# When adaLN steps run inside an expert loop, and when the weight ring goes on: steps from token 2 every 8 instead of 4 every 9, and a gate at 58 tokens instead of 60

## The chip, the cores and the metric

One Trainium2 chip, 8 cores, each running the same program on its own 32 of the 256 frames (with the frames that its convolution reaches back to). The time of a run is the device time of the slowest of the eight cores, in microseconds.

## What is computed

Two layers; in each, a modulation vector comes from the conditioning vector, a gated mixer is added to x, and then a product-key expert mixer (PEER) is added:

```python
for l in range(DEPTH):                                   # DEPTH = 2
    mod = silu(c) @ ada_w[l] + ada_b[l]                  # six vectors of 1024: sh1, sc1, g1, sh2, sc2, g2
    h = rmsnorm(x, norm1_g[l]) * (1 + sc1) + sh1
    za, zb, zp, zg = split(h @ w_in[l] + b_in[l])        # 1024 x 5120
    conv_out = silu(layernorm(causal_conv31(za * sigmoid(zb)))) @ w_conv_out[l]
    y = gate_a * conv_out + gate_b * pool_out            # gates = sigmoid(zg)
    x = x + g1 * (y @ w_out[l] + b_out[l])
    h = rmsnorm(x, norm2_g[l]) * (1 + sc2) + sh2
    # 8 heads, top 16 of 128 x 128 keys: 128 experts for each token
    act = gelu(einsum("thkd,td->thk", peer_u[expert], h))
    x = x + g2 * einsum("thk,thkd->td", softmax(scores) * act, peer_v[expert])
out = rmsnorm(x, final_g)
```

## The kernel before, in words

It is written engine by engine, each with its own fixed order of instructions and explicit semaphores.

**Two streams of data.** All dense weights come through a ring of 14 slots (`RING`), in chunks of 128 x 2048 floats, 1024 KB. SyncE (SP) issues them in the order `STREAM`, 124 in all; the load of chunk n waits until chunk n - 14 has been used (`w_mm` counts matmul chunks, `dve_used` the adaLN chunks). The experts come by indirect gathers that GpSimd (POOL) issues: one for each token, 128 rows of 8 KB (u and v of an expert side by side), 1024 KB too, into one of five buffers (`GBUF`). Layer 0 has 62 tokens on each core, layer 1 has 32.

**The expert loop.** Token i goes through: gather landed and `broadcast(i)` done (TensorE, L998, h of the token on all partitions); DVE's product and sum (L816); ScalarE's gelu and gate (L544, L549); TensorE's V matmuls (L1016), which raise `v_mm`. POOL may issue the gather for token i + 5 when V of token i is done. TensorE does `broadcast(i + 1)`, then an `ada_sum` if one stands at i, then V of token i.

**adaLN inside the loop.** A modulation vector is 1 x 1024 times 1024 x 1024: four ring chunks. DVE multiplies and accumulates one chunk in an `ada_step` (two instructions, L577 or L580). When the four are through, TensorE sums over partitions in `ada_sum` (L863, 8 matmuls) and DVE takes the result in `take_mod` (L589). In layer 0's loop six vectors are done so: G2 of layer 0, and SH1, SC1, SH2, G1, SC2 of layer 1. `ADA_FIRST + j * ADA_APART` is the token at which vector j begins, with a step at every second token, the sum at +8 and the take at +9. Each `ada_step` frees a ring slot, and so lets SP issue a chunk. Layer 1's loop has one vector, its own G2, from token `ADA_FIRST`.

**The gate.** Behind the adaLN chunks of layer 1 the stream has its GLU0 and GLU1 (8 chunks) and then ZP and all the rest. The first eight are let into the ring as slots come free in the loop. Ahead of the ninth, SP waits for `v_mm`:

```python
if n == PLACE[(1, "w", GLU0, 0)] + PREFETCH:     # PREFETCH = 8
    sp.wait_ge(v_mm, TOKENS[0] - 2)              # TOKENS[0] = 62
```

From that point six slots are free at once; later ones come free only as layer 1's first matmuls (L883, `project`) use GLU0. Those come after the last token: the sum is transposed (L898), added to x (L829, L833), normed (L607, L853, L613), modulated (L631).

Of the kernel before, what the change touches and what calls it, by code (L numbers as in the profile page):

```python
# [94 lines left out]
def build(nc, x, vectors, mask_in, inv_in, weights, experts, out):  # L95
    ctx = ExitStack()
    with ctx:
# [3 lines left out]
        def sem(name):  # L101
            return ctx.enter_context(nc.semaphore(name))
# [132 lines left out]
        v_mm = sem("v_mm")  # L235
# [49 lines left out]
        TOKENS = [WIN - p0 for p0 in PEER0]  # L285
# [14 lines left out]


        ADA_BETWEEN = ([(0, G2)] + [(1, v) for v in MOD_ORDER[:-1]], [(1, G2)])
        ADA_FIRST, ADA_APART, ADA_EVERY = 4, 9, 2
        ADA_STEP, ADA_SUM, ADA_TAKE = ([{} for _ in range(DEPTH)] for _ in range(3))
        for l in range(DEPTH):
            for j, (la, v) in enumerate(ADA_BETWEEN[l]):
# [8 lines left out]
        @block.sync  # L315
        def _(sp):
            sp.dma_start(vecs[:, :], vectors[:, :]).then_inc(inputs_in, 16)
            sp.dma_start(x_t[:, :, :], x[:, :, :]).then_inc(inputs_in, 16)
            sp.dma_start(mask[:, :], mask_in[:, :]).then_inc(inputs_in, 16)
            sp.dma_start(inv[:, :, :], inv_in[:, :, :]).then_inc(inputs_in, 16)  # L320
            for n, chunk in enumerate(STREAM):
                if n >= RING:

                    old = STREAM[n - RING]
                    if old[1] == "ada":
                        sp.wait_ge(dve_used, DVE_ORDER[old] + 1)
                    elif old[1] == "pool":
                        sp.wait_ge(pool_mm, old[0] + 1)
                    elif old[1] == "keys":
                        sp.wait_ge(score_mm, 2 * (old[0] + 1))  # L330
                    else:
                        sp.wait_ge(w_mm, W_ORDER[old] + 1)
                if n == PLACE[(1, "w", GLU0, 0)] + PREFETCH:

                    sp.wait_ge(v_mm, TOKENS[0] - 2)
                sp.dma_start(ring[:, n % RING, :], weights[n]).then_inc(ring_full[n % RING], 16)
            sp.wait_ge(fin_ready, 1)
            sp.dma_start(out[:, :, :], fin).then_inc(out_done, 16)
            sp.wait_ge(out_done, 16)
# [217 lines left out]
        def _(dve):  # L557
# [7 lines left out]
            def ada_step(chunk):  # L565

                l, _, v, i = chunk
                a = l * N_MOD + MOD_ORDER.index(v)
                acc = ada_acc[:, a % 2, :]
                wait_chunk(dve, chunk)  # L570
                for half in range(2):
                    k, w = 2 * i + half, ring[:, chunk_slot(chunk), half * D:(half + 1) * D]
                    if k == 0:
                        if a >= 2:

                            dve.wait_ge(ada_mm, a - 1)
                        last = dve.tensor_scalar(acc, w, c_act[:, 0:1], None, ALU.mult)  # L577
                    else:
                        dve.drain()  # L579
                        last = dve.scalar_tensor_tensor(acc, w, c_act[:, k:k + 1], acc, ALU.mult, ALU.add)  # L580
                last.then_inc(dve_used, 1)
# [442 lines left out]
def build_program(nc):  # L1024
    def given(name, shape):
        return nc.dram_tensor(name, shape, F32, kind="ExternalInput").ap()
    args = [given("in_x", [P, KD, WIN]), given("in_vectors", [P, NVEC]), given("in_mask", [P, WIN]),
            given("in_inv", [P, len(WINDOWS), 64]), given("in_weights", [len(STREAM), P, CHUNK]),
            [given(f"in_experts{l}", [EXPERTS, 2 * D]) for l in range(DEPTH)],
            nc.dram_tensor("out_x", [P, KD, OWN], F32, kind="ExternalOutput").ap()]  # L1030
    build(nc, *args)
# [65 lines left out]
```

## Time and profile before

| | |
|---|---|
| time, median of 3 runs | 711.45 us (711.36 to 713.34) |
| profiled execution, slowest core's span | 720.0 us (cores 713.6 to 720.0) |
| TensorE busy | 440.3 us, 61% |
| DVE busy | 382.1 us, 53% |
| ScalarE, GpSimd busy | 132.9 us, 126.5 us |
| moved by DMA | 230.08 MB, mean 320 GB/s |
| of it the ring's queue, the gathers' queue | 131.14 MB, 98.57 MB |

The profile is one execution with the hardware profiler on, read on its slowest core, core 1, unless another is named; its span, 720.0 us, is what the profile has for its own time, and the runs beside it were taken without the profiler. Times in it are microseconds from the core's first instruction. A row of a timeline has start, duration, engine, line of the kernel, operation, output and inputs, the number of instructions merged, and in brackets how long the engine was idle before and what ended that. A row of windows has, for a stretch, the busy time of TensorE, of its weight loads, DVE, ScalarE and GpSimd with counts, the clock granted to TensorE (1.00 is 2.4 GHz, 0.50 is 1.2 GHz), the mean busy share of the core's 16 DMA engines, and GB/s.

### The profile page before, as it was taken

The page shows a single profiled execution, that of the slowest core. Times are in us where ns is not written, and L with a number is a line of the kernel's source. Part 1 is how long each engine was busy: PE and PEld are TensorE (multiplying, and loading weights), DVE is VectorE, ACT ScalarE, POOL GpSimd, SP SyncE. Part 2 cuts the span into 40 slices and gives each one's busy share as a digit, 9 for nine tenths or more (in the row PEclk, how much of TensorE's full clock was granted, in tenths as well). Part 3 has the DMA queues.
Part 4 walks back from the last instruction along what each step waited for, and adds up shares of the span by engine and source line. Part 5 has one row for each costly group of instructions (what it writes and reads, how often), then busy time and mean ns, then how long its engine had stood idle before and what let it go on. Part 6 is the DMA issues. An engine that isn't in the chain of part 4 may idle for free.

```text
span 720.0 us, 5898 instructions; the slowest of 8 cores (713.6 to 720.0 us)
## 1 busy us (share of the span) xinstructions
PE 440.3 (61%) x1880; PEld 176.3 (24%) x1880; DVE 382.1 (53%) x665; ACT 132.9 (18%) x436; POOL 126.5 (18%) x149
## 2 busy tenths in 40 slices
PE   0179994656721455856575666775985543566765
PEld 0133332323311111313121221232333222123221
DVE  3745997363394255554535555755381236474434
ACT  3001125002101111111111111223144101122222
POOL 1000033000002131212222222420012004233230
PEclk9998896668965595777578675977897685557555
DMA  8999999999999999999999999996999998999993
GB/s 255 329 337 335 327 329 326 333 339 332 336 327 335 327 336 333 332 330 337 333 337 336 326 339 335 314 337 212 330 337 346 338 331 239 277 326 337 333 334 147
DMA packets 32350, 230.08 MB, mean 320 GB/s; under 512 B 3776, under 2 KB 4032, under 8 KB 4544
## 3 DMA queue, kind: packets, MB, share of 16 engines
q1 hardware_dynamic: 18576, 131.14, 54.2%
q0 software_dynamic: 13744, 98.57, 42.2%
q8 instruction: 15, 0.25, 0.2%
q14 instruction: 15, 0.12, 0.1%
HBM read 229.56 MB, written 0.13 MB: 319 GB/s over the span
## 4 chain that ended last, share of the span: by engine, by line
DMA 53%; PE 23%; DVE 13%; issue 4%; ACT 3%; DVEq 2%; POOL 1%; SPq 0%; ACTq 0%; POOLq 0%
DMA gather<-in_experts,idx 36%; DMA ring<-in_weights 17%; PE ps L883 14%; PE ps L1016 4%; DVE product L816 3%; DVE ada_acc L580 3%; PE ps L863 2%; PE ps L898 1%; PE ps L998 1%; POOL gather L398 1%; DVEq L579 1%; ACT wz L549 1%; DVE gather L723 1%; ACT acts L544 1%; DVE gather L770 1%
## 5 line engine op out<-in xcount | busy, mean ns | idle before, releaser
L1016 PE MATMUL ps<-gather,wz 128*32 128x256 f32 (+1 forms) x504 | 129.5, 735 | 134.9 <-ACT wz L549 132.0
L816 DVE SCALAR_TENSOR_TENSOR product<-gather,ps 128x1024 f32<-128x1024 f32 x94 | 114.8, 1222 | 179.4 <-DMA gather<-in_experts,idx 157.5
L883 PE MATMUL ps<-ring,gather 128*32 128x256 f32 (+2 forms) x768 | 157.2, 581 | 35.5 <-DMA ring<-in_weights 23.2
L398 POOL DMA_INDIRECT gather<-in_experts,idx x93 | 95.7, 1030 | 412.0 <-PE ps L1016 245.8
L580 DVE SCALAR_TENSOR_TENSOR ada_acc<-ring,c_act,ada_acc 128x1024 f32<-128x1024 f32 x84 | 108.0, 1286 | 10.4 <-DMA ring<-in_weights 3.5
L998 PE MATMUL ps<-h_rows,sel 128*128 128x512 f32 x188 | 97.2, 613 | 1.5 <-ACT sel L532 0.8
L883 PEld LDWEIGHTS ps<-ring,gather 128*32 128x32 f32 (+2 forms) x768 | 54.3, 148 | 125.2 <-issue 98.8
L544 ACT ACTIVATE acts<-dots 128x1 f32<-128x1 f32 x94 | 19.2, 204 | 295.5 <-DVE product L816 292.0
L1016 PEld LDWEIGHTS ps<-gather,wz 128*32 128x32 f32 (+1 forms) x504 | 21.8, 154 | 187.5 <-ACT wz L549 181.9
L998 PEld LDWEIGHTS ps<-h_rows,sel 128*128 128x128 f32 x188 | 40.8, 269 | 100.1 <-issue 66.6
L863 PE MATMUL ps<-ones,ada_acc 128*128 128x1 f32 x192 | 34.4, 309 | 33.6 <-DVE ada_acc L580 33.6
L470 ACT ACTIVATE rows_sb<-ps 128x512 f32<-128x512 f32 (+2 forms) x22 | 12.7, 578 | 179.4 <-PE ps L883 175.4
L863 PEld LDWEIGHTS ps<-ones,ada_acc 128*128 128x128 f32 x192 | 35.6, 280 | 35.3 <-DVE ada_acc L580 34.1
L653 DVE TENSOR_TENSOR product<-gather,vecs 128x992 f32<-128x992 f32 x24 | 30.4, 1306 | 1.0
L532 ACT ACTIVATE sel<-ident 128x128 fp32r<-128x128 f32 x94 | 27.5, 294 | 12.6 <-DVE gate_w L808 12.6
L549 ACT ACTIVATE wz<-acts,gate_w 128x1 f32<-128x1 f32 x94 | 27.9, 297 | 6.5
L656 DVE TENSOR_REDUCE gather<-product 128x32 f32<-128x992 f32 x24 | 27.4, 1181 | 0.9
L366 POOL TENSOR_TENSOR gather<-gather,mask 128x376 f32<-128x376 f32 (+1 forms) x4 | 3.2, 800 | 122.2 <-ACT gather L477 122.2
L853 PE MATMUL ps<-red,mean_w 128*128 128x64 f32 (+2 forms) x18 | 5.5, 399 | 29.4 <-DVE red L607 29.4
L898 PE MATMUL ps<-ident,rows_sb 128*128 128x128 f32 (+1 forms) x84 | 14.7, 301 | 6.4 <-ACT rows_sb L470 4.8
L718 DVE MAX8 top_v<-ps 128x8 f32<-128x128 f32 x12 | 2.8, 286 | 28.6 <-PE ps L956 28.6
L975 PE MATMUL ps<-ident,pick_idx 128*64 128x64 f32 (+1 forms) x8 | 1.7, 316 | 24.5 <-DVE pick_idx L783 24.5
(110 smaller groups left out, 232.7 us busy)
## 6 DMA issues: line engine op xcount, KB each, us to landing
ring<-in_weights SPq DMA_DIRECT2D x124, 1024.0 KB, 33.2
gather<-in_experts,idx POOLq DMA_INDIRECT x93
vecs<-in_vectors SPq DMA_DIRECT2D x1, 400.0 KB, 3.8
x_t<-in_x SPq DMA_DIRECT2D x1, 376.0 KB, 4.4
inv<-in_inv SPq DMA_DIRECT2D x1, 128.0 KB, 6.3
out_x<-gather SPq DMA_DIRECT2D x1, 128.0 KB, 1.7
gather<-in_experts,idx_upper POOLq DMA_INDIRECT x4
mask<-in_mask SPq DMA_DIRECT2D x1, 47.0 KB, 5.0
```

The lines of the kernel that those rows point to most:

```text
L398: pool.indirect_dma_start(gather[rows, n % GBUF, :], None, experts[l][:, :], bass.IndirectOffsetOnAxis(ap=places[:, m:m + 1], axis=0)).the ...
L532: act.activation(sel[:, n % 2, :], ident2[:, m:m + 1].broadcast_to([P, P]), ACT.Copy).then_inc(sel_ready, 1)
L544: act.activation(acts[:, m:m + 1], dots[:, m:m + 1], ACT.Gelu)
L549: act.activation(wz[:, n % NWZ, 63:64], acts[:, m:m + 1], ACT.Copy, scale=gate_w[:, m:m + 1]).then_inc(wz_ready, 1)
L580: last = dve.scalar_tensor_tensor(acc, w, c_act[:, k:k + 1], acc, ALU.mult, ALU.add)
L653: dve.tensor_tensor(taps[b], windows, w.unsqueeze(1).broadcast_to([P, CONV_T, TAPS]), ALU.mult)
L656: dve.tensor_reduce(conv[:, j, t:t + CONV_T], taps[b], axis=AX.X, op=ALU.add)
L816: dve.scalar_tensor_tensor(product[:, 0, :].rearrange("p (b n) -> p b n", b=2), gather[:, n % GBUF, 0:D].rearrange("p (b n) -> p b n", b=2 ...
L863: last = pe.matmul(ps[:, ADA_BANK, v * KD + j:v * KD + j + 1], ada_acc[:, a % 2, j * P:(j + 1) * P], ones[:, 0:1], start=True, stop=True)
L883: last = pe.matmul(ps[part * count:(part + 1) * count, bank, 0:width], src[:, k, at_:at_ + count], ring[:, slot, w:w + width], start=(k == 0),
L998: last = pe.matmul(ps[:, CAST_BANK + 2 * (n % 2) + half, :], sel[:, n % 2, :], h_rows[:, half * 512:(half + 1) * 512], start=True, stop=True)
L1016: last = pe.matmul(ps[q * s:(q + 1) * s, V_BANK, 0:width], wz[:, n % NWZ, 63 - col:63 - col + s], gather[:, n % GBUF, D + q * width:D + (q ...
```

## The change

Two constants of the schedule and the number in SP's wait:

```diff
         ADA_BETWEEN = ([(0, G2)] + [(1, v) for v in MOD_ORDER[:-1]], [(1, G2)])
-        ADA_FIRST, ADA_APART, ADA_EVERY = 4, 9, 2
+        ADA_FIRST, ADA_APART, ADA_EVERY = 2, 8, 2
...
                 if n == PLACE[(1, "w", GLU0, 0)] + PREFETCH:

-                    sp.wait_ge(v_mm, TOKENS[0] - 2)
+                    sp.wait_ge(v_mm, TOKENS[0] - 4)
                 sp.dma_start(ring[:, n % RING, :], weights[n]).then_inc(ring_full[n % RING], 16)
```

In layer 0's loop, vector j's steps stand at tokens 4 + 9j, 6 + 9j, 8 + 9j, 10 + 9j before (the last, for SC2, at 49, 51, 53, 55, its sum at 57, its take at 58), and at 2 + 8j to 8 + 8j now (SC2 at 42, 44, 46, 48, sum at 50, take at 51). In layer 1's loop the steps of G2 move from 4, 6, 8, 10 to 2, 4, 6, 8. SP's queue has the same instructions in the same order.

TensorE at the end of layer 0's loop, before. L998 is the broadcast of a token's h, L1016 the V matmuls, L863 `ada_sum`, L898 the first transposes after the loop; the `x4` are the last two tokens:

```order
L1016 MATMUL ps<-gather,wz 64x512 x2
L998 MATMUL ps<-h_rows,sel 128x512 x2
L863 MATMUL ps<-ones,ada_acc 128x1 x8
L1016 MATMUL ps<-gather,wz 64x512 x2
L998 MATMUL ps<-h_rows,sel 128x512 x2
L1016 MATMUL ps<-gather,wz 64x512 x2
L998 MATMUL ps<-h_rows,sel 128x512 x2
L1016 MATMUL ps<-gather,wz 64x512 x2
L998 MATMUL ps<-h_rows,sel 128x512 x2
L1016 MATMUL ps<-gather,wz 64x512 x4
L898 MATMUL ps<-ident,rows_sb 128x128 x4
```

The sum stands ahead of V of token 57, with five V's behind it. TensorE in the same loop now, around the last sum:

```order
L1016 MATMUL ps<-gather,wz 64x512 x2
L998 MATMUL ps<-h_rows,sel 128x512 x2
L863 MATMUL ps<-ones,ada_acc 128x1 x8
L1016 MATMUL ps<-gather,wz 64x512 x2
L998 MATMUL ps<-h_rows,sel 128x512 x2
```

The neighbours are alike, but the V behind the sum is that of token 50, and twelve V's stand from there to the end of the loop.

DVE at the same place, before: L816 is a token's product, L580 an `ada_step`, L589 the take, L829 the first instruction after the loop:

```order
L580 SCALAR_TENSOR_TENSOR ada_acc<-ring,c_act,ada_acc 128x1024 x2
L816 SCALAR_TENSOR_TENSOR product,dots<-gather,ps 128x1024 x3
L589 TENSOR_TENSOR mod<-ps,vecs 128x8
L816 SCALAR_TENSOR_TENSOR product,dots<-gather,ps 128x1024 x3
L829 TENSOR_TENSOR product<-ps,mod 128x512
```

And now:

```order
L580 SCALAR_TENSOR_TENSOR ada_acc<-ring,c_act,ada_acc 128x1024 x2
L816 SCALAR_TENSOR_TENSOR product,dots<-gather,ps 128x1024 x3
L589 TENSOR_TENSOR mod<-ps,vecs 128x8
L816 SCALAR_TENSOR_TENSOR product,dots<-gather,ps 128x1024 x10
L829 TENSOR_TENSOR product<-ps,mod 128x512
```

The last ten products (tokens 52 to 61) have no adaLN work among them, where it was the last three.

DVE at the start of the loop, before (L808 is the last instruction ahead of the loop, L577 the first half of a vector's first step):

```order
L808 COPY gate_w<-ps 128x64
L816 SCALAR_TENSOR_TENSOR product,dots<-gather,ps 128x1024 x5
L577 TENSOR_SCALAR ada_acc<-ring,c_act 128x1024
L580 SCALAR_TENSOR_TENSOR ada_acc<-ring,c_act,ada_acc 128x1024
L816 SCALAR_TENSOR_TENSOR product,dots<-gather,ps 128x1024 x2
```

And now:

```order
L808 COPY gate_w<-ps 128x64
L816 SCALAR_TENSOR_TENSOR product,dots<-gather,ps 128x1024 x3
L577 TENSOR_SCALAR ada_acc<-ring,c_act 128x1024
L580 SCALAR_TENSOR_TENSOR ada_acc<-ring,c_act,ada_acc 128x1024
L816 SCALAR_TENSOR_TENSOR product,dots<-gather,ps 128x1024 x2
```

The first step, and with it the first ring slot that comes free in the loop, stands behind three products instead of five.

## Rows read from the trace of the kernel before

**Rows 1.** The page's 40 slices of 18 us: DMA busy share in tenths, and GB/s.

```profile
DMA  8999999999999999999999999996999998999993
GB/s 255 329 337 335 327 329 326 333 339 332 336 327 335 327 336 333 332 330 337 333 337 336 326 339 335 314 337 212 330 337 346 338 331 239 277 326 337 333 334 147
```

**Rows 2.** Spans and mean granted clock of the cores.

```profile
core 1: 720.0 us, clock 0.728
core 2: 713.6 us, clock 0.705
...
core 4: 718.7 us, clock 0.697
```

**Rows 3.** Timeline of core 1, end of layer 0's loop and first matmuls of layer 1.

```profile
477.46 1.22 DVE L816 SCALAR_TENSOR_TENSOR product<-gather,ps 128x1024 f32<-128x1024 f32 x1
...
478.02 1.72 PE L1016 MATMUL ps<-gather,wz 128*64 128x512 f32 x4 [2.69 <-issue]
...
480.69 3.41 PE L863 MATMUL ps<-ones,ada_acc 128*128 128x1 f32 x16
...
487.32 1.22 DVE L816 SCALAR_TENSOR_TENSOR product<-gather,ps 128x1024 f32<-128x1024 f32 x1 [3.02 <-PE ps L998]
...
490.65 20.57 SPq L336 DMA_DIRECT2D ring<-in_weights  x10
...
491.37 1.22 DVE L816 SCALAR_TENSOR_TENSOR product<-gather,ps 128x1024 f32<-128x1024 f32 x1 [0.44 <-PE ps L998]
...
501.99 2.83 PE L883 MATMUL ps<-ring,gather 128*64 128x512 f32 x6 [2.25 <-DVE gather L631]
```

**Rows 4.** Windows of 2 us on core 1.

```profile
486.00:488.00 2.00, 2.00 (x6) 0.72 (x6) 0.68 (x1) 0.00 (x0) 0.00 (x0) 0.50 0.54 221
488.00:490.00 2.00, 2.00 (x10) 0.49 (x6) 0.85 (x3) 0.70 (x3) 0.00 (x0) 0.86 0.05 20
...
492.00:494.00 2.00, 1.40 (x8) 0.20 (x4) 0.60 (x2) 0.50 (x2) 0.00 (x0) 1.00 0.58 156
```

**Rows 5.** One window, 486 to 494 us: of the eight cores' rows those of cores 1, 2, 4.

```profile
486.00:494.00 8.00, 7.03 (x22) 1.91 (x22) 3.69 (x6) 1.70 (x7) 0.00 (x0) 0.84 0.30 101
...
486.00:494.00 8.00, 4.16 (x12) 1.21 (x12) 1.44 (x4) 2.73 (x6) 0.00 (x0) 0.67 0.99 384
...
486.00:494.00 8.00, 4.71 (x18) 1.55 (x18) 2.46 (x4) 2.92 (x8) 0.00 (x0) 0.96 0.94 309
```

**Rows 6.** Timeline of core 2, end of layer 0's loop.

```profile
475.62 1.22 DVE L816 SCALAR_TENSOR_TENSOR product<-gather,ps 128x1024 f32<-128x1024 f32 x1
...
481.68 1.22 DVE L816 SCALAR_TENSOR_TENSOR product<-gather,ps 128x1024 f32<-128x1024 f32 x1 [1.50 <-DMA gather<-in_experts,idx]
...
488.34 1.22 DVE L816 SCALAR_TENSOR_TENSOR product<-gather,ps 128x1024 f32<-128x1024 f32 x1 [2.13 <-DMA gather<-in_experts,idx]
...
484.75 33.50 SPq L336 DMA_DIRECT2D ring<-in_weights  x14
...
483.56 1.08 PE L1016 MATMUL ps<-gather,wz 128*64 128x512 f32 x4 [0.68 <-ACT wz L549]
```

**Rows 7.** Timeline of core 1, matmuls of layer 1 (OUT, last of Q1).

```profile
558.32 1.07 PE L883 MATMUL ps<-ring,gather 128*32 128x256 f32 x16 [1.88 <-DMA ring<-in_weights]
...
589.87 1.07 PE L883 MATMUL ps<-ring,gather 128*32 128x256 f32 x16 [1.77 <-DMA ring<-in_weights]
```

**Rows 8.** Windows of core 3, start of layer 0's loop.

```profile
252.00:255.00 3.00, 2.46 (x9) 0.76 (x7) 1.48 (x3) 0.70 (x3) 0.94 (x1) 0.70 0.41 164
...
240.00:262.00 22.00, 12.98 (x33) 3.78 (x32) 10.26 (x15) 4.18 (x18) 4.82 (x6) 0.66 0.90 289
```

**Rows 9.** Timeline of core 1, products of tokens 1 and 2 in layer 0.

```profile
243.04 1.22 DVE L816 SCALAR_TENSOR_TENSOR product<-gather,ps 128x1024 f32<-128x1024 f32 x1 [5.35 <-DMA gather<-in_experts,idx]
...
248.10 1.22 DVE L816 SCALAR_TENSOR_TENSOR product<-gather,ps 128x1024 f32<-128x1024 f32 x1 [3.83 <-DMA gather<-in_experts,idx]
```

**Rows 10.** Window of core 4, end of layer 0's loop, gathers alone.

```profile
450.00:486.00 36.00, 28.65 (x102) 12.31 (x100) 23.33 (x32) 7.61 (x34) 12.16 (x10) 0.83 0.95 300
```

## Prediction

> **What bounds the kernel now.** I began with the 40 slices of the page. The row for the DMA engines reads 9 nearly everywhere and GB/s stays near 335; only the first slice, the 28th (486 to 504 us, 212 GB/s), the 34th and 35th and the last fall off [rows 1]. So the kernel is bound by bytes: 1024 KB, which is 1.05 MB, takes 3.13 us at 335 GB/s, for a ring chunk and a token's gather alike. What can be won is time in which the engines have nothing to move. Then the cores: the slowest has 720.0 us, core 4 has 718.7, core 2 has 713.6 [rows 2]. The runs shown have a median of 711.45 us, 8.5 us under the profiled span; I carry a difference over in microseconds.
>
> Of the four dips, the change acts on the 28th slice, the end of layer 0's expert loop. Core 1 in order of time [rows 3]: the product of token 57 runs at 477.46 and V of token 56 at 478.02; then TensorE does `ada_sum` for SC2 (3.41 us at a granted clock of half, 1.2 GHz), so V of token 57 waits for it, product 59 waits 3.02 us for TensorE, and the gate in SP's queue (60 tokens done) opens only at 490.65. The gathers, though, had landed: in windows of 2 us the DMA share is 0.54, 0.05, and 0.58 again in 492 to 494 [rows 4]. The gathers end near 487.1 and the ring's data starts near 492.8. Over 486 to 494 the idle part is 0.70 x 8 = 5.6 us on core 1, but 0.1 us on core 2 and 0.5 us on core 4; the eight shares lie between these ends and give 21.3 us in all, 2.7 us as a mean [rows 5]. Core 2 shows the same place with TensorE at 2.4 GHz: product 59 at 481.68, its V from 483.56 for 1.08 us, the gate at 484.75, product 61 at 488.34 as its data lands, no gap [rows 6].
>
> Is idle DMA time there paid for in full? In layer 1 matmuls of OUT wait for a ring chunk at 558.32 and the last chunk of Q1 is waited for at 589.87 [rows 7]; between, the slices read 9 [rows 1]. The 30 chunks behind the gate up to that one take 30 x 3.13 = 94 us, and 492.8 + 94 = 587, close to it. So a ring that starts 1 us sooner brings the second layer's expert indices 1 us sooner, as long as it doesn't run full or dry.
>
> **The change part by part.**
>
> *The gate at 58.* The ring has 8 chunks of GLU in place, and six more slots are free when the gate opens. With the gate at 58, the event is V of token 57. On core 2, V is done 2.96 us after its product starts (481.68 to 483.56 + 1.08 [rows 6]); product 57 started at 475.62, so the gate would open at 478.6 and data flow 2 us later (490.65 to 492.8 [rows 3, 4]), at 480.6, while gathers go on to about 488: 7 us of overlap. On core 1, with `ada_sum` gone from there, V of 57 follows V of 56 and a broadcast at half clock, done near 483, data at 485, 2 us before the gathers end at 487.1. I take 4.5 us as the middle, nearer core 1, since most cores look like it.
>
> The overlap costs something. When gathers meet a ring backlog, they slow down: at the start of the loop the products of tokens 1 and 2 wait 5.35 and 3.83 us for their data and stand 5.06 us apart [rows 9], against 3.13 us alone. Taken at an even share, an overlap of x us puts the last product x us after the gathers' own end. From product 61 to the first GLU matmul is 10.6 us (491.37 to 501.99), the four matmuls of a chunk take 1.9 us (2.83 us for six [rows 3]), and the next ring data comes 2 us later: 14.5 us. Six chunks last 18.8 us after the gathers' own end. The new gap is thus x + 14.5 - 18.8 = x - 4.3: nothing at x = 2, 0.2 us at 4.5, 2.7 us at 7. With core 2's longer way (12.0 us where core 1 has 10.6) 4.1 us is the upper bound; I take 0.7 us. So this part brings 2.7 - 0.7 = 2.0 us on the mean core and 5.6 - 0.7 = 4.9 us on core 1, but costs core 4 about 0.2 us and at worst 3.6.
>
> The Trainium skill ("DMA: Bandwidth & Descriptors", section "Queues, rings and completion order") says that each DMA engine goes round its queues packet by packet, so two queues with work each get a turn. By that rule the overlap is always shared, and rival 1 is what it would do here.
>
> *Six vectors at 2 + 8j instead of 4 + 9j.* The count of DVE steps (24), of `ada_sum` (6) and of ring chunks (18 before the gate) is unchanged; SP's queue keeps its order. What moves: SC2's sum goes from token 57 to token 50, its take from 58 to 51, the last DVE step (2.65 us) from token 55 to 48. The last tokens have nothing beside them; that is the 3.41 us that I have used above and is not counted again. The first step frees a ring slot at token 2 rather than token 4. In before, the ring is full there, and only gathers move: core 3 has a share of 0.41 in 252 to 255, and 0.90 over 240 to 262, 2.2 us idle [rows 8]. The eight cores lose 0 to 2.2 us there, 0.7 as a mean; about 0.4 of it should go. Token 2's step needs a chunk that was loaded long before, so it waits for nothing.
>
> The price: ring chunks are used up sooner (the last before the gate is released at token 36, not 42), so for six more tokens, 19 us, gathers run alone. In 450 to 486, where they do so already, core 4 has a share of 0.95 [rows 10], the best core 1.00; at 2% that is 0.4 us lost, with bounds of 0 and 1.0.
>
> *Layer 1.* G2's four steps come at tokens 2 to 8 instead of 4 to 10. DVE waits for gathers between its products; a step of 2.7 us without cover would cost that once. Four gathers are in flight beside it: nothing.
>
> **Sum.** For the mean core 2.0 + 0.4 - 0.4 = 2.0 us. The time is that of the slowest core, and the gap is what spreads them (core 1 slowest with 5.6, core 2 fastest with 0.1), so evening it out is worth a little more: 0.5 us. 720.0 - 2.5 = 717.5 in the profile, and 711.45 - 2.5 = 709.0 us. A change under 0.3% (2.1 us) can't be told from none by this measurement.
>
> **The rivals.**
> 1. *Overlap decides; slower.* If TensorE is prompt on all cores, the gate opens 7 us before the gathers end everywhere. The last gathers land 7 us late, GLU starts late, and the ring runs full for up to 4.1 us. It decides where x - 4.3 is above the gap that the core has now, as on cores 2 and 4 [rows 5]. Core 4 at 718.7 + 3.6 = 722.3 would then be the slowest: 711.45 + 2.3 = 713.8. For it: two cores are prompt now. Against: the ramp of the ring's data is slow, and core 2's last product shows no delay from the ring that started before it. Chance 0.17.
> 2. *The slowest core is one without the gap; no change.* Core 4 has 718.7 us with 0.5 us idle at the gate; if such a core sets the time, only 720.0 - 718.7 = 1.3 us are there: 710.2 us, or 711.4 where it gives that back. The change then doesn't do what it does on the others. Chance 0.28.
> 3. *All of it.* No new gap, and the start of the loop mended too: 5.6 + 0.4 = 6.0 us, 705.5 us. Against: some core is always late. Chance 0.17.
> 4. The forecast, 1.5 to 4 us less, chance 0.38.
>
> **How the numbers follow.** Faster by over 0.3%: rival 3 (0.17), most of the forecast's range (0.30), a little of rival 2 (0.03), 0.50. Slower: most of rival 1, 0.16. The rest, 0.34, is within 0.3%. The likeliest case gives 709.0; the range reaches down to rival 3, 705.5, and up short of rival 1's worst, to 713.0. The likeliest one's own range is 707.4 to 710.
>
> **What would show it.** In the changed kernel's profile: (a) the gate opens right after V of token 57, and the 28th slice rises from 212 to above 290 GB/s; (b) no core has under 0.8 share between its last gather and the first GLU matmul; (c) the last products wait for gathers, not for TensorE, and stand 4 us and more apart, with the last product no earlier than before; (d) if rival 1 holds, the share falls off 20 us after the gate instead; (e) first layer-1 gather 2 to 5 us earlier on cores like core 1; (f) no window of 3 us under 0.8 near 252 us. The prediction is wrong if gathers alone run below 0.95 share for the longer stretch, or if the second layer's chain turns out to be bound by compute, so that a fuller ring brings nothing.

## The result, and the profile after

| kernel | median | runs |
|---|---|---|
| before | 711.27 us | 7 (709.46 to 713.34) |
| changed | 713.83 us | 7 (712.76 to 715.67) |

The ratio is 1.0042, 95% interval 1.0027 to 1.0058: the change costs 2.6 to 3.0 us. In a later series the same two kernels gave 1.0066 (1.0043 to 1.0089). The forecast was 709.0 us, 2.5 us faster, with a range up to 713.0; it was wrong in sign. What came is rival 1, in place and sign.

The profiled spans say the opposite of the times and can't be used for the comparison: this profile's slowest core has 710.8 us, that of before 720.0 [rows 2]. The profile of before ran at 0.9 to 1.6% fewer GB/s than all later ones (334.8 as the mean of the cores in 18 to 216 us, against 337.9 to 340.2), in stretches that the change doesn't touch. So I compare idle time inside each profile, not spans. The 40 slices of the changed kernel on core 4, its slowest, DMA share in tenths and GB/s:

```profile
DMA  8999999999999999999999999999699999999994
GB/s 265 337 341 341 337 340 337 342 343 336 345 343 337 343 339 332 335 343 339 335 338 330 341 342 290 327 345 338 224 337 335 346 343 235 284 331 337 336 342 138
```

Against [rows 1], the dip at the end of layer 0's loop has not gone. It is nearly as deep (224 GB/s, where it was 212) and stands one slice later. Spans of three cores of the changed kernel:

```profile
core 1: 709.4 us, clock 0.708
core 2: 706.1 us, clock 0.721
...
core 4: 710.8 us, clock 0.686
```

The changed kernel's core 1 in order of time (start, duration, engine, line, operation, tiles, idle time before and what ended it), from the product of token 57 to the first GLU matmuls, to be read beside [rows 3]:

```profile
469.21 1.22 DVE L816 SCALAR_TENSOR_TENSOR product<-gather,ps 128x1024 f32<-128x1024 f32 x1 [2.22 <-DMA gather<-in_experts,idx]
472.30 1.22 DVE L816 SCALAR_TENSOR_TENSOR product<-gather,ps 128x1024 f32<-128x1024 f32 x1 [1.86 <-DMA gather<-in_experts,idx]
476.21 1.22 DVE L816 SCALAR_TENSOR_TENSOR product<-gather,ps 128x1024 f32<-128x1024 f32 x1 [2.68 <-DMA gather<-in_experts,idx]
480.83 1.22 DVE L816 SCALAR_TENSOR_TENSOR product<-gather,ps 128x1024 f32<-128x1024 f32 x1 [3.39 <-DMA gather<-in_experts,idx]
486.89 1.22 DVE L816 SCALAR_TENSOR_TENSOR product<-gather,ps 128x1024 f32<-128x1024 f32 x1 [4.83 <-DMA gather<-in_experts,idx]
...
472.28 45.80 SPq L336 DMA_DIRECT2D ring<-in_weights  x15
...
498.85 11.26 PE L883 MATMUL ps<-ring,gather 128*64 128x512 f32 x40 [2.24 <-DVE gather L631]
...
502.56 7.90 SPq L336 DMA_DIRECT2D ring<-in_weights  x5
```

The gate opens at 472.28, 3.1 us after product 57 starts, prompt as step (a) said. No product waits for TensorE any more; all wait for gathers, and these slow down as the ring's data comes in: 3.1, 3.9, 4.6, 6.1 us from one to the next. The first GLU matmul is at 498.85, and the next ring load that a used chunk sets free is issued at 502.56. Windows of 1 us on that core, with DMA share and GB/s as the last two numbers, show what that leaves idle:

```profile
495.00:496.00 1.00, 0.08 (x1) 0.09 (x1) 0.93 (x2) 0.00 (x0) 0.00 (x0) 0.50 0.98 410
496.00:497.00 1.00, 0.61 (x2) 0.42 (x2) 0.01 (x1) 0.34 (x2) 0.00 (x0) 0.50 0.60 254
497.00:498.00 1.00, 0.00 (x0) 0.00 (x0) 0.93 (x2) 1.00 (x1) 0.00 (x0) 0.50 0.20 82
...
502.00:503.00 1.00, 1.00 (x4) 0.26 (x2) 0.00 (x0) 0.00 (x0) 0.00 (x0) 0.50 0.00 0
503.00:504.00 1.00, 1.00 (x6) 0.35 (x4) 0.00 (x0) 0.00 (x0) 0.00 (x0) 0.59 0.58 33
...
505.00:506.00 1.00, 1.00 (x6) 0.31 (x4) 0.00 (x0) 0.00 (x0) 0.00 (x0) 1.00 0.38 66
506.00:507.00 1.00, 1.00 (x8) 0.39 (x6) 0.00 (x0) 0.00 (x0) 0.00 (x0) 1.00 1.00 393
```

The last gather landed by 486.89, when its product starts, and the ring is full at about 496.6; until 506 hardly a byte moves. In [rows 4] most of the idle stretch lay *ahead* of the gate, for want of permission; now it lies some 24 us behind, for want of a free slot. One window over the whole place, 480 to 512 us, of cores 1, 4 and 6 of the changed kernel:

```profile
480.00:512.00 32.00, 18.33 (x66) 6.30 (x68) 8.11 (x18) 7.03 (x16) 0.26 (x1) 0.68 0.76 254
...
480.00:512.00 32.00, 18.46 (x62) 6.51 (x64) 8.11 (x18) 6.86 (x16) 0.00 (x0) 0.65 0.84 284
...
480.00:512.00 32.00, 21.32 (x74) 7.46 (x76) 10.05 (x23) 6.53 (x14) 0.68 (x1) 0.65 0.88 310
```

That is 7.7 us idle on core 1, 5.1 on core 4, 3.8 on core 6, the least of all eight; before, the same window had 5.8, 0.6 and 1.3. Every core now has a gap.

### The profile page after: what moved, and what is told of

Its sections match the earlier page's. It is cut to its first block, busy times and chain, and to the rows that moved or that the text cites. A ratio compares the mean times of both kernels' runs of the same rounds, so it can differ in the third digit from the quotient of the medians.

```text
span 710.8 us, 5898 instructions; the slowest of 8 cores (702.8 to 710.8 us)
## 1 busy us (share of the span) xinstructions
PE 457.3 (64%) x1880; PEld 184.6 (26%) x1880; DVE 381.0 (54%) x665; ACT 132.4 (19%) x436; POOL 125.0 (18%) x149
## 4 chain that ended last, share of the span: by engine, by line
DMA 47%; PE 28%; DVE 13%; issue 4%; ACT 3%; DVEq 2%; POOL 1%; SPq 0%; ACTq 0%; POOLq 0%
DMA gather<-in_experts,idx 33%; PE ps L883 17%; DMA ring<-in_weights 11%; PE ps L1016 5%; DVE ada_acc L580 3%; PE ps L863 3%; DVE product L816 2%; DMA gather<-in_experts,idx_upper 2%; DMA gather<-in_experts,idx_single 2%; PE ps L898 1%; POOL gather L398 1%; PE ps L998 1%; DVE gather L723 1%; ACT wz L549 1%; DVEq L815 1%
## 5 line engine op out<-in xcount | busy, mean ns | idle before, releaser
L1016 PE MATMUL ps<-gather,wz 128*32 128x256 f32 (+1 forms) x504 | 131.9, 748 | 127.3 <-ACT wz L549 127.2
L816 DVE SCALAR_TENSOR_TENSOR product<-gather,ps 128x1024 f32<-128x1024 f32 x94 | 114.8, 1221 | 176.1 <-DMA gather<-in_experts,idx 157.5
L883 PE MATMUL ps<-ring,gather 128*32 128x256 f32 (+2 forms) x768 | 165.2, 614 | 19.7 <-DMA ring<-in_weights 5.8
L580 DVE SCALAR_TENSOR_TENSOR ada_acc<-ring,c_act,ada_acc 128x1024 f32<-128x1024 f32 x84 | 108.0, 1285 | 10.2 <-DMA ring<-in_weights 3.1
L998 PE MATMUL ps<-h_rows,sel 128*128 128x512 f32 x188 | 98.5, 620 | 1.5 <-ACT sel L532 0.8
L883 PEld LDWEIGHTS ps<-ring,gather 128*32 128x32 f32 (+2 forms) x768 | 57.0, 154 | 113.5 <-issue 91.4
L544 ACT ACTIVATE acts<-dots 128x1 f32<-128x1 f32 x94 | 19.1, 203 | 293.7 <-DVE product L816 293.7
L1016 PEld LDWEIGHTS ps<-gather,wz 128*32 128x32 f32 (+1 forms) x504 | 22.1, 156 | 180.3 <-ACT wz L549 177.6
L998 PEld LDWEIGHTS ps<-h_rows,sel 128*128 128x128 f32 x188 | 41.4, 273 | 101.4 <-issue 69.4
L863 PE MATMUL ps<-ones,ada_acc 128*128 128x1 f32 x192 | 37.4, 325 | 33.4 <-DVE ada_acc L580 33.4
L863 PEld LDWEIGHTS ps<-ones,ada_acc 128*128 128x128 f32 x192 | 38.8, 302 | 35.1 <-DVE ada_acc L580 33.9
L470 ACT ACTIVATE rows_sb<-ps 128x512 f32<-128x512 f32 (+2 forms) x22 | 12.7, 578 | 180.5 <-PE ps L883 175.0
L898 PE MATMUL ps<-ident,rows_sb 128*128 128x128 f32 (+1 forms) x84 | 15.6, 315 | 6.4 <-ACT rows_sb L470 4.8
```

The costliest lines, as they stand in the source:

```text
L816: dve.scalar_tensor_tensor(product[:, 0, :].rearrange("p (b n) -> p b n", b=2), gather[:, n % GBUF, 0:D].rearrange("p (b n) -> p b n", b=2 ...
L863: last = pe.matmul(ps[:, ADA_BANK, v * KD + j:v * KD + j + 1], ada_acc[:, a % 2, j * P:(j + 1) * P], ones[:, 0:1], start=True, stop=True)
L883: last = pe.matmul(ps[part * count:(part + 1) * count, bank, 0:width], src[:, k, at_:at_ + count], ring[:, slot, w:w + width], start=(k == 0),
L898: last = pe.transpose(dst, rows_sb[0:rows, n % 2, j * P:(j + 1) * P], ident[0:rows, 0:rows])
L998: last = pe.matmul(ps[:, CAST_BANK + 2 * (n % 2) + half, :], sel[:, n % 2, :], h_rows[:, half * 512:(half + 1) * 512], start=True, stop=True)
L1016: last = pe.matmul(ps[q * s:(q + 1) * s, V_BANK, 0:width], wz[:, n % NWZ, 63 - col:63 - col + s], gather[:, n % GBUF, D + q * width:D + (q ...
```

## The experiments

Each was timed beside runs of the kernel before on its chip. "Idle" is (1 - DMA share) x 72 us over 440 to 512 us, the mean of the eight cores of the kernel's own profile; shares have two digits, so 0.7 us is one unit on one core and 0.1 in a mean.

| kernel | steps | gate | PREFETCH | idle | ratio (95%) |
|---|---|---|---|---|---|
| before, first profile | 4 + 9j | 60 | 8 | 3.3 | 1 |
| before again | 4 + 9j | 60 | 8 | 2.1 | 0.9998 (0.9983 to 1.0012) |
| changed, first series | 2 + 8j | 58 | 8 | 5.9 | 1.0042 (1.0027 to 1.0058) |
| changed again | 2 + 8j | 58 | 8 | 6.0 | 1.0066 (1.0043 to 1.0089) |
| gate alone | 4 + 9j | 58 | 8 | 4.9 | 1.0019 (1.0000 to 1.0039) |
| schedule alone | 2 + 8j | 60 | 8 | 1.0 | 0.9988 (0.9971 to 1.0005) |
| gate 59 | 2 + 8j | 59 | 8 | 3.3 | 1.0014 (0.9997 to 1.0030) |
| gate 54 | 2 + 8j | 54 | 8 | 17 (to 580 us) | 1.0231 (1.0201 to 1.0261) |
| six ahead | 2 + 8j | 58 | 6 | 0.6 | 0.9964 (0.9951 to 0.9978) |
| four ahead | 2 + 8j | 58 | 4 | 0.4 | 0.9980 (0.9964 to 0.9996) |
| six ahead, gate 60 | 2 + 8j | 60 | 6 | 1.5 | 0.9980 (0.9961 to 0.9999) |
| six ahead, gate 59 | 2 + 8j | 59 | 6 | 0.6 | 0.9966 (0.9954 to 0.9979) |
| six ahead, old steps | 4 + 9j | 60 | 6 | 1.7 | 0.9996 (0.9980 to 1.0013) |
| six ahead, old steps, gate 58 | 4 + 9j | 58 | 6 | 0.5 | 0.9985 (0.9968 to 1.0003) |

**The two halves apart.** The gate alone, against the kernel before:

```diff
-                    sp.wait_ge(v_mm, TOKENS[0] - 2)
+                    sp.wait_ge(v_mm, TOKENS[0] - 4)
```

> Steps stay at 4 + 9j, only the gate goes from 60 to 58 tokens. Theory A (what costs is the gate: ring data moved before the last gathers land is missing as cover between the last product and the first GLU chunk that is used up; that way is about 19 us long, 12.0 + 3.7 + the time to new data, and six chunks are 18.8 us): some loss, but less than in the changed kernel, since on cores where the sum for SC2 still stands ahead of V of token 57 the gate opens later: 711.3 to 713.3 us, ratio 1.000 to 1.003, and a DMA share under 0.6 somewhere in 494 to 506 us on most cores. Theory B (what costs is the schedule: steps at 2 + 8j use up ring chunks sooner and leave a longer stretch of gathers alone): no loss, ratio 1.000 or, as my forecast had it, a gain to 0.997.

713.53 us, ratio 1.0019 with an interval that starts at 1.0000. Idle 4.9 us: more than before, less than in the whole change. The cores of this one profile differ, and point to the cause. Cores 0 and 2 in 480 to 512 us:

```profile
480.00:512.00 32.00, 24.37 (x96) 8.43 (x96) 12.66 (x27) 8.21 (x20) 0.69 (x1) 0.84 1.00 343
...
480.00:512.00 32.00, 18.32 (x68) 6.33 (x68) 8.10 (x18) 7.03 (x16) 0.57 (x1) 0.73 0.80 267
```

On core 0 the sum for SC2 still holds up TensorE: its gate opens 5.0 us ahead of the last product, and nothing is idle. On core 2 the gate opens 12.2 us ahead of it, and 6.4 us are idle.

The schedule alone, against the kernel before:

```diff
-        ADA_FIRST, ADA_APART, ADA_EVERY = 4, 9, 2
+        ADA_FIRST, ADA_APART, ADA_EVERY = 2, 8, 2
```

> Steps at 2 + 8j, gate back at 60 tokens. Theory A: a gain, since nothing stands ahead of the last V's and the gate opens about 1.5 us before the gathers end: DMA share in 486 to 506 us above 0.9 on most cores, 708 to 710 us, ratio 0.995 to 0.998. Theory B: as the changed kernel, 713.8 us, ratio 1.004.

711.44 us, ratio 0.9988: the gain is smaller than expected and its interval touches 1.0005, but theory B, 1.004, is out. The idle stretch is all but gone. Its core 4 in 480 to 512 us, the core with the lowest share:

```profile
480.00:512.00 32.00, 21.99 (x84) 7.89 (x84) 10.61 (x25) 7.72 (x19) 0.69 (x1) 0.79 0.97 323
```

So the two edits work against each other. With the sum for SC2 out of the way, V is prompt, and a gate at 60 opens at the right moment, 2.1 to 3.7 us ahead of the last product. A gate at 58 then opens too early on every core, and earlier than with the old schedule: 13.5 us ahead of the last product as the mean of the cores, where the gate alone gave 10.2.

**The dose: the gate at 54 and at 59.** Against the changed kernel, 54 first:

```diff
-                    sp.wait_ge(v_mm, TOKENS[0] - 4)
+                    sp.wait_ge(v_mm, TOKENS[0] - 8)
```

> Steps at 2 + 8j, gate at 54 tokens (TOKENS[0] - 8). Theory A: all six chunks are in the ring before the last gather lands, so nothing covers the way to the first free slot: some 19 us idle on every core where the changed kernel has 4 to 8, 13 us more: 724 to 728 us, ratio near 1.02. Theory B: the gate doesn't matter, 713.8 us, ratio 1.004.

728.3 us, ratio 1.0231. Core 0's last seven products (timeline):

```profile
465.68 1.22 DVE L816 SCALAR_TENSOR_TENSOR product<-gather,ps 128x1024 f32<-128x1024 f32 x1 [1.67 <-DMA gather<-in_experts,idx]
469.87 1.22 DVE L816 SCALAR_TENSOR_TENSOR product<-gather,ps 128x1024 f32<-128x1024 f32 x1 [2.96 <-DMA gather<-in_experts,idx]
476.23 1.22 DVE L816 SCALAR_TENSOR_TENSOR product<-gather,ps 128x1024 f32<-128x1024 f32 x1 [5.13 <-DMA gather<-in_experts,idx]
482.38 1.22 DVE L816 SCALAR_TENSOR_TENSOR product<-gather,ps 128x1024 f32<-128x1024 f32 x1 [4.92 <-DMA gather<-in_experts,idx]
...
500.87 1.22 DVE L816 SCALAR_TENSOR_TENSOR product<-gather,ps 128x1024 f32<-128x1024 f32 x1 [4.67 <-DMA gather<-in_experts,idx]
```

From the third on they stand 5.9 to 6.5 us apart, twice the 3.1 us of a gather that has the engines to itself: as long as the ring has a backlog it takes every second turn. The Trainium skill, page "DMA: Bandwidth & Descriptors", section "Queues, rings and completion order", has the queues of an engine served in turn, and the trace agrees: 5.9 to 6.5 us beside a backlog, 3.1 us alone. And windows of 6 us on core 0:

```profile
498.00:504.00 6.00, 2.07 (x6) 0.29 (x4) 1.23 (x2) 0.50 (x2) 0.00 (x0) 0.50 0.61 228
504.00:510.00 6.00, 1.95 (x7) 0.82 (x5) 2.52 (x4) 2.71 (x4) 0.00 (x0) 0.50 0.00 0
510.00:516.00 6.00, 3.75 (x10) 1.51 (x12) 3.12 (x10) 1.80 (x3) 0.00 (x0) 0.50 0.00 0
516.00:522.00 6.00, 6.00 (x28) 2.10 (x26) 0.00 (x0) 0.00 (x0) 0.00 (x0) 0.89 0.59 161
```

With all six chunks in the ring before the last gather lands, nothing covers the way to the next free slot: 2.3 + 6 + 6 + 2.5 = 16.8 us with no data. That is nearly the whole length of the way, measured with no cover on it.

The gate at 59:

```diff
-                    sp.wait_ge(v_mm, TOKENS[0] - 4)
+                    sp.wait_ge(v_mm, TOKENS[0] - 3)
```

> Steps at 2 + 8j, PREFETCH 8, gate at 59 tokens, between the gate alone at 60 (idle part 0.4 us as the mean of the cores in 480 to 512 us) and the changed kernel's 58 (5.6 us). If idle time grows with each chunk's time by which the gate opens ahead of the gathers' end: 2 to 3 us idle as the mean of the cores, 712 to 713 us, ratio 1.000 to 1.002. If there is a step between 60 and 58 (a race lost or won at one point) it equals one of its neighbours: 0.999 or 1.004.

712.5 us, ratio 1.0014, idle 3.3 us: between its neighbours. Gate 60, 59, 58, 54 give 1.0, 3.3, 5.9, 17 us idle, 2.3 to 2.9 us for each token, and ratios of 0.9988, 1.0014, 1.0042, 1.0231. No step is seen; of each chunk (3.1 us) that the ring moves before the last gather lands, most is missing behind it.

**Cover on the way: PREFETCH.** If the changed kernel lacks cover, then holding back more chunks until the gate opens must cure it, with schedule and gate as they are:

```diff
-PREFETCH = 8
+PREFETCH = 6
```

> The changed kernel (steps at 2 + 8j, gate at 58 tokens) with PREFETCH 6 for 8: two chunks fewer are loaded ahead of the gate, so eight of them, 25 us, are left behind it. Theory A: the eight cover the whole way of 19 us in spite of the overlap; the idle stretch of 4 to 8 us on all cores is gone, up to 1 us left: 5 us under the changed kernel, 708 to 710 us, ratio 0.995 to 0.998. Theory B: unchanged from the changed kernel, 713.8 us, ratio 1.004.

709.74 us, ratio 0.9964 (0.9951 to 0.9978). The gathers meet the ring as before. Core 2, timeline, last products, gate and first GLU matmuls:

```profile
471.59 1.22 DVE L816 SCALAR_TENSOR_TENSOR product<-gather,ps 128x1024 f32<-128x1024 f32 x1 [1.59 <-DMA gather<-in_experts,idx]
477.19 1.22 DVE L816 SCALAR_TENSOR_TENSOR product<-gather,ps 128x1024 f32<-128x1024 f32 x1 [4.37 <-DMA gather<-in_experts,idx]
483.49 1.22 DVE L816 SCALAR_TENSOR_TENSOR product<-gather,ps 128x1024 f32<-128x1024 f32 x1 [5.07 <-DMA gather<-in_experts,idx]
...
468.74 51.22 SPq L336 DMA_DIRECT2D ring<-in_weights  x20
...
495.45 10.65 PE L883 MATMUL ps<-ring,gather 128*64 128x512 f32 x40 [2.24 <-DVE gather L631]
```

The gate opens 14.8 us before the last product, and products stand up to 6.3 us apart, as in the changed kernel. But the window of 480 to 512 us on the same core has a share of 1.00:

```profile
480.00:512.00 32.00, 21.38 (x84) 7.41 (x82) 10.26 (x23) 6.53 (x14) 0.69 (x1) 0.70 1.00 335
```

So late gathers cost nothing by themselves; what costs is a ring that is full while nobody else has work for the DMA engines. One constant turns +2.6 us into -2.7 us, each against the kernel before of its own series.

Still more cover, against the changed kernel:

```diff
-PREFETCH = 8
+PREFETCH = 4
```

> The changed kernel with PREFETCH 4: ten chunks behind the gate, 31 us, over a way of 19 us plus an overlap of up to 8. More cover than is needed is worth nothing: as with PREFETCH 6, 709 to 710 us, ratio 0.995 to 0.998, idle part under 1 us. If instead layer 1's first matmuls then run short of weights, L883 waits for the ring near 500 us and the time goes up by that, to 712.

709.29 us beside 710.92 of before, ratio 0.9980 (0.9964 to 0.9996), idle 0.4 us. No further gain, and no loss that can be told from PREFETCH 6.

PREFETCH 6 with the gate at 60, against the changed kernel:

```diff
-PREFETCH = 8
+PREFETCH = 6
...
-                    sp.wait_ge(v_mm, TOKENS[0] - 4)
+                    sp.wait_ge(v_mm, TOKENS[0] - 2)
```

> Steps at 2 + 8j, gate at 60, PREFETCH 6. The gap at the loop's end is already 0.4 us with PREFETCH 8 and gate 60. If only idle time at the loop's end matters, nothing is left to win against that kernel: 710 to 711.5 us, ratio 0.997 to 0.999, and equal to gate 58 with PREFETCH 6 within 1 us. If PREFETCH 6 helps in another way (fewer ring chunks among the gathers), 709 us, ratio 0.995.

709.27 us, ratio 0.9980. Nothing is idle in 480 to 512 us, but 1.5 us are just at the gate (on core 4 in 474 to 478 us, with the gate at 474.96). With two chunks fewer among the gathers the last product comes 8.3 us sooner than with the schedule alone (475.6 against 483.8 us, means of the cores).

PREFETCH 6 with the gate at 59, against the changed kernel:

```diff
-PREFETCH = 8
+PREFETCH = 6
...
-                    sp.wait_ge(v_mm, TOKENS[0] - 4)
+                    sp.wait_ge(v_mm, TOKENS[0] - 3)
```

> Steps at 2 + 8j, gate at 59, PREFETCH 6: between gate 60 (1.4 us idle in 440 to 512 us, most of it ahead of the gate) and gate 58 (0.6 us), both with PREFETCH 6. Idle part 0.5 to 1 us, 709 to 710 us, ratio 0.996 to 0.998, no difference from the other two that can be told.

708.27 us beside 710.53, ratio 0.9966 (0.9954 to 0.9979). With gate 58 and PREFETCH 6 the best of all, as good as each other.

**Is it the schedule that helps?** The kernel before with PREFETCH 6 alone:

```diff
-PREFETCH = 8
+PREFETCH = 6
```

> The kernel before with PREFETCH 6 alone (steps at 4 + 9j, gate at 60). Its idle time at the loop's end, 2.9 us as a mean of the cores and up to 5.8, lies ahead of the gate, since the sum for SC2 holds up the V's and so the gate; more chunks behind the gate don't fill that. Theory A: 711.5 to 712.5 us, ratio 0.998 to 1.000, with the idle stretch at 486 to 494 us still there on cores at half clock. If cover is all that matters whatever the schedule: 709.7 us, ratio 0.996.

710.17 us, ratio 0.9996 (0.9980 to 1.0013): no gain. The idle time is at the gate as expected, but not in 486 to 494 us: on core 4 it lies in 472 to 477. The gathers end sooner (last product at 475.0 us as the mean of the cores, against 481.7 in the second profile of before, below). Core 4, products of tokens 59 to 61, gate, and one window of 10 us:

```profile
471.85 1.22 DVE L816 SCALAR_TENSOR_TENSOR product<-gather,ps 128x1024 f32<-128x1024 f32 x1 [3.02 <-PE ps L998]
473.73 1.22 DVE L816 SCALAR_TENSOR_TENSOR product<-gather,ps 128x1024 f32<-128x1024 f32 x1 [0.65 <-PE ps L998]
474.92 15.04 SPq L336 DMA_DIRECT2D ring<-in_weights  x9
475.64 1.22 DVE L816 SCALAR_TENSOR_TENSOR product<-gather,ps 128x1024 f32<-128x1024 f32 x1 [0.68 <-PE ps L998]
```

```profile
470.00:480.00 10.00, 8.12 (x28) 2.41 (x26) 3.69 (x7) 3.03 (x9) 0.00 (x0) 0.90 0.51 172
```

Share 0.51, 4.9 us idle, behind the 3.02 us wait for TensorE that the sum for SC2 makes, as in [rows 3].

Old schedule, PREFETCH 6 and the gate at 58, against the kernel before:

```diff
-PREFETCH = 8
+PREFETCH = 6
...
-                    sp.wait_ge(v_mm, TOKENS[0] - 2)
+                    sp.wait_ge(v_mm, TOKENS[0] - 4)
```

> Steps at 4 + 9j, gate at 58, PREFETCH 6: the gate half of the change with the cover that it lacked. The sum for SC2 still holds up the V's, but the gate opens before the gathers end, so no idle time ahead of it, and eight chunks lie behind it. If the two idle stretches (ahead of the gate, and ring full behind it) are all there is, and the schedule of the steps brings nothing by itself: under 1 us idle, 709 to 710.5 us, ratio 0.996 to 0.998, as with steps at 2 + 8j. If the schedule matters by itself: 0.999 to 1.000.

708.77 us beside 710.53, ratio 0.9985 (0.9968 to 1.0003), idle 0.5 us. Idle time went as expected; the ratio lies between what the two alternatives gave, and its interval holds both. Whether the schedule brings anything beyond the idle time at this place stays open.

**Repeats.** The kernel before, unedited:

> The kernel before, unchanged, for a second profile of it (the first had a span of 720.0 us, the others here have 705 to 712) and for how far two series of one kernel differ. Ratio 1.000 within 0.002. Idle part as a mean of the cores in 440 to 512 us: 2.5 to 3.5 us if the first profile was typical; if it is near 1.5 us, the loss of the changed kernel against it is larger than the first profile says.

710.39 us beside 710.53, ratio 0.9998, idle 2.1 us against 3.3 in the first profile, with core 4 as its worst:

```profile
480.00:512.00 32.00, 24.64 (x96) 8.34 (x96) 14.03 (x27) 7.85 (x19) 0.69 (x1) 0.82 0.88 283
```

On which cores the gap falls changes from one execution to the next (cores 1, 7, 0, 3 in the first profile, core 4 here). The start of the loop (240 to 270 us) had 0.7 us idle as a mean in the first profile and 0.15 us here: most of what I wanted to win there was chance.

The changed kernel, unedited:

> The changed kernel, unchanged, beside the others of this chip: ratio 1.003 to 1.006, idle part 5 to 6.5 us as a mean of the cores in 440 to 512 us, all of it between the last product and the first free slot.

714.79 us beside 710.53, ratio 1.0066, idle 6.0 us, not all of it behind the last product (0.4 us of it lies in 440 to 480).

## Why the prediction was wrong

*What bounds it: right.* Over the profiles of the table the time follows the idle time of the DMA engines at this one place, to about the width of the intervals, from 0.9964 at 0.6 us to 1.0231 at 17 us. The changed kernel has 5.9 us, before has 2.1 to 3.3: 2.6 to 3.8 us more. Measured were 2.6 us more (3.0 by the ratio) in the first series and 4.3 (4.7 by the ratio) in the second. The second layer carries the difference to the end, as [rows 7] said.

*The gate at 58, and this is the step that failed.* The prediction put the new gap at x + 14.5 - 18.8 = x - 4.3 us, 0.2 us at an overlap of 4.5, and took 0.7; measured is 5.6 us as the mean of the cores in 480 to 512, 7.7 on core 1, and even the stated upper bound of 4.1 was too low. The mechanism was rival 1's. Three terms were mis-sized, all the same way; core 1 of the changed kernel has each:

- *A chunk of GLU takes 3.7 us, not 1.9.* I took four of the six records in [rows 3]; a chunk has eight. From 498.85 to the next issue at 502.56 it is 3.7 us.
- *The way in all: 19.1 us, not 14.5.* From product 61 to the GLU matmul it is 12.0 us (486.89 to 498.85), where I took the shorter 10.6 us. TensorE, which waits for gathers, has a granted clock of 0.50 there; in [rows 4] it has 1.00, after it had been made busy by the very backlog that the change removes. Behind the issue, the share is back at 1.00 only at 506.
- *The last product is 8.5 us after the gathers' bytes, not 4.5.* This one is an estimate. From 469.21, when product 57 starts, to 496.6, the engines move some 9 chunks' worth (27.4 us at 341 GB/s and 1.05 MB): six are the ring's, so three gathers' worth was left, not four, and alone it would have been done at 478.4. The last product starts at 486.89. The delay by the overlap itself (17.7 us for four products, 12.7 on core 2 of before [rows 6]) was 5.0 us, near the middle that I took; what I missed is the 3 to 4 us between the end of the bytes and the product.

With the measured terms the same sum gives 8.5 + 19.1 - 18.8 = 8.8 us against the 7.7 of the window, in which some DMA engines are busy again from 503.

Two of the signs named ahead say the same. Sign (b) failed: on core 1 the share is 0.20 in 497 to 498 us, before the first GLU matmul. Sign (d), that of rival 1, came: the share falls off 24 us after the gate.

*The gain on the gap of before: right in kind, too large in size.* The stretch ahead of the gate is gone on all cores; the second profile of before has 2.1 us idle in 440 to 512 us, not 3.3, so there was less to win.

*The schedule: right that it is harmless and takes the sum out of the way*, wrong that this only helps. With the gate at 58 promptness is what does harm: 4.9 us idle and 1.0019 with the old steps, 5.9 us and 1.0042 (1.0066 in the repeat) with the new; the intervals of 1.0019 and 1.0042 overlap, that of the repeat lies above. I had taken the sum away from core 1 and still put only 2 us of overlap there; it was delayed by 5.0.

*The start of the loop:* 0.26 us idle in 240 to 270 us after the change, as forecast; but 0.15 us in the second profile of before. *The longer stretch of gathers alone:* share 0.99 to 1.00 in 440 to 470 us on all cores of the changed kernel, so at most 0.3 us; with the schedule alone it was 0.5 us as the mean of the cores. The 0.4 taken was about right. *Layer 1's steps:* no run separates them from layer 0's; the cost of nothing is not tested.

*The rivals.* Rival 1 had 0.17 and the right mechanism, place and sign. That its 713.8 us is also the measured time is luck: it comes from a new gap of at most 4.1 us, on core 4, which has 5.1. I set it aside because core 2 of before shows no delay from a ring that starts ahead of its last product; that overlap was under 2 us and says little about one of 8. Rival 2 rested on which core was slowest in one profile; in the repeat it was another.

## What to carry to other kernels

When two streams share the DMA engines and one of them is let go again near the end of a phase, count what is left of it when the other ends: this must cover the whole way from the last data of the phase to the first buffer that comes free in the next (here 17 to 19 us, six chunks are 18.8). Letting it go earlier makes the remainder smaller, not larger, and delays the other; a bigger reserve (PREFETCH 8 to 6) is what helps. And two edits that each act on the same moment have to be worked out together: the one that makes a signal prompt turned a good threshold of the other into a bad one.

## What the runs showed of the hardware

- With a backlog on both queues the gathers go at half speed: 5.9 to 6.5 us for 1 MB (gate 54, core 0), 3.1 alone. A ring backlog opened late in the loop thus doubles the time of what is still to land.
- TensorE's granted clock falls to 0.50 (1.2 GHz) where it waits for slowed gathers, 484 to 503 us on core 1 of the changed kernel, and the work behind the loop is then done at that level: 12.0 us from the last product to the first GLU matmul. The kernel before has both: 10.6 us on cores 0, 1, 3 and 5, where TensorE had V's queued, and 12.0 on cores 2 and 6.
- Between two profiles of one kernel the slowest span was 720.0 and 708.4 us, while two series of times differ by 0.02% in ratio. A profile is for where time goes, not for how much.
